# Token rows and their picking matrix on 128 partitions instead of 80, in a streaming encoder step

### What is the reference?

```python
        e = (jnp.take_along_axis(i1, top_c // PEER_TOPK, axis=-1) * N_KEYS
             + jnp.take_along_axis(i2, top_c % PEER_TOPK, axis=-1))
        g = jax.nn.softmax(top_s, axis=-1).astype(xb.dtype)
        h = jax.nn.gelu(jnp.einsum('thkd,td->thk', expert_u[e], xb), approximate=False)
        return jnp.einsum('thk,thkd->td', g * h, expert_v[e])
```

### Which lines change?

The tile of the token rows, its high and low part and the picking matrix get 128 partitions. Partitions 64 to 127 of the token rows are cleared by GpSimd first (the token rows 64 to 79 are written over afterwards), and VectorE waits for that. The picking matrix is copied from all 128 rows of the identity, whose rows 80 to 127 are zero in the columns used. The products at L1206 and L1207 so have 128 rows to sum over instead of 80; their columns and their number are the same.

```diff
-        x_own, x_norm, ada_g2 = sb("x_own", [OWN, D]), sb("x_norm", [OWN, D]), sb("ada_g2", [OWN, D])
+        x_own, x_all, ada_g2 = sb("x_own", [OWN, D]), sb("x_norm", [P, D]), sb("ada_g2", [OWN, D])
+        x_norm = x_all[0:OWN]
...
-        pick = sb("pick_tokens", [OWN, PART, GROUPS, QUAD], F32R)
+        pick = sb("pick_tokens", [P, PART, GROUPS, QUAD], F32R)
...
-        x_hi, x_lo = (sb(f"token_{n}", [OWN, D], F32R) for n in ("hi", "lo"))
+        x_hi, x_lo = (sb(f"token_{n}", [P, D], F32R) for n in ("hi", "lo"))
...
             def _(pool):
+                pool.memset(x_all[P // 2:P, :], 0.0).then_inc(cleared, 1)
+                pool.wait_ge(cleared, 1)
                 pool.memset(wide_w[:], 0.0).then_inc(zeroed, 1)
                 for i in range(GROUPS):
-                    op = pool.tensor_copy(pick[:, :, i, :], k["ident"][0:OWN, i * PART:(i + 1) * PART].unsqueeze(2).broadcast_to([OWN, PART, QUAD]))
+                    op = pool.tensor_copy(pick[:, :, i, :], k["ident"][:, i * PART:(i + 1) * PART].unsqueeze(2).broadcast_to([P, PART, QUAD]))
...
-                act.activation(x_hi[:], x_norm[:], ACT.Copy).then_inc(x_split, 1)
+                act.activation(x_hi[:], x_all[:], ACT.Copy).then_inc(x_split, 1)
...
+                dve.wait_ge(cleared, 1)
                 normed(0)
...
-                dve.tensor_tensor(x_lo[:], x_norm[:], x_hi[:].bitcast(F32), ALU.subtract).then_inc(x_split, 1)
+                dve.tensor_tensor(x_lo[:], x_all[:], x_hi[:].bitcast(F32), ALU.subtract).then_inc(x_split, 1)
```

More of the change, by code:

```diff
@@ L1066, in tail_stage @@
             c.sem(f"search_{n}") for n in ("step", "shifted", "exp", "found", "gate", "index"))
-        (pick_ready, zeroed, half_full, half_read, summed_up, gelu, weighed, widened, summed, copied, joined, added, done, square_done,
+        (pick_ready, cleared, zeroed, half_full, half_read, summed_up, gelu, weighed, widened, summed, copied, joined, added, done, square_done,
          last_root, stored) = (
-            c.sem(f"expert_{n}") for n in ("pick", "zeroed", "half_full", "half_read", "hidden", "gelu", "weighed", "widened", "summed",
+            c.sem(f"expert_{n}") for n in ("pick", "rows_cleared", "zeroed", "half_full", "half_read", "hidden", "gelu", "weighed", "widened", "summed",
                                            "copied", "joined", "added", "done", "square", "root", "stored"))
```

### Where does the old version spend its time?

How to read it: one execution, slowest core, us unless ns; L and a number is a source line. 1 busy time by engine, 2 the same in 40 slices (tenths; PEclk the granted TensorE clock), 3 DMA queues, 4 the chain that set the end, 5 groups by cost and what they waited for, 6 DMA issues and landing times. The chain is left out here.

```text
span 1637.8 us, 17000 instructions; the slowest of 8 cores (1609.9 to 1637.8 us)
## 1 busy us (share of the span) xinstructions
PE 1427.9 (87%) x7074; PEld 879.7 (54%) x7074; DVE 596.8 (36%) x1166; ACT 243.4 (15%) x283; POOL 324.6 (20%) x244
## 2 busy tenths in 40 slices
PE   6799986888889998989999899899968967968975
PEld 4377963456657796757776433336515613613621
DVE  3333343512122231212235311335734743743622
ACT  2122232311111221212223200110000000000001
POOL 0233400021212231212220000012233223223221
PEclk9788878899999998999999999997577579578568
DMA  9988538785756645676776999789989989999985
GB/s 291 309 253 266 174 104 247 247 270 208 285 204 245 224 134 181 231 250 235 265 260 196 317 300 318 270 288 332 335 293 340 346 286 341 353 307 338 339 294 221
DMA packets 103405, 438.09 MB, mean 267 GB/s; under 512 B 15848, under 2 KB 16112, under 8 KB 81840
## 3 DMA queue, kind: packets, MB, share of 16 engines
q1 hardware_dynamic: 71632, 260.73, 47.2%
q0 software_dynamic: 23040, 167.78, 30.0%
q10 hardware_dynamic: 8656, 8.48, 1.8%
HBM read 431.05 MB, written 5.90 MB: 267 GB/s over the span
## 5 line engine op out<-in xcount | busy, mean ns | idle before, releaser
L184 POOL TENSOR_TENSOR weight_lo<-weight_raw,weight_hi 128x1024 fp32r<-128x1024 f32 x66 | 158.5, 2411 | 599.4 <-ACT weight_hi L173 599.4
L173 ACT ACTIVATE weight_hi<-weight_raw 128x1024 fp32r<-128x1024 f32 x162 | 171.5, 1059 | 602.9 <-DMA weight_raw<-in_w_kv 174.9
L1206 PE MATMUL psum<-token_hi,pick_tokens 80*128 80x512 f32 x320 | 191.8, 599 | 8.7 <-DVE hidden L1485 8.7
L1207 PE MATMUL psum<-token_lo,pick_tokens 80*128 80x512 f32 x320 | 181.4, 567 | 0.0
L184 DVE TENSOR_TENSOR weight_lo<-weight_raw,weight_hi 128x1024 fp32r<-128x1024 f32 x96 | 124.8, 1306 | 137.8 <-ACT weight_hi L173 136.9
L1218 PE MATMUL psum<-expert_rows_low,group_weights 128*32 128x512 f32 x320 | 118.6, 709 | 61.6 <-DMA expert_rows_high<-in_expert_v,expert_index 28.0
L325 PE MATMUL psum<-xm_hi,weight_hi 128*128 128x264 f32 x800 | 166.9, 290 | 4.6 <-POOL weight_lo L184 2.7
L325 PE MATMUL psum<-xm_lo,weight_hi 128*128 128x264 f32 x800 | 164.8, 288 | 0.0
L235 PE MATMUL psum<-weight_raw,const_cond 128*32 128x512 f32 x768 | 134.4, 673 | 34.7 <-DMA weight_raw<-in_w_ada 34.5
L325 PE MATMUL psum<-xm_hi,weight_lo 128*128 128x264 f32 x800 | 164.5, 287 | 0.0
L325 PEld LDWEIGHTS psum<-xm_hi,weight_hi 128*128 128x128 f32 x800 | 126.3, 192 | 10.2 <-issue 6.8
(11 more groups left out here) (231 smaller groups left out, 1505.3 us busy)
## 6 DMA issues: line engine op xcount, KB each, us to landing
weight_raw<-in_w_ada SPq DMA_DIRECT2D x192, 512.0 KB, 8.1
weight_raw<-in_w_gate SPq DMA_DIRECT2D x64, 512.0 KB, 7.1
weight_raw<-in_w_kv SPq DMA_DIRECT2D x48, 512.0 KB, 6.2
weight_raw<-in_w_query_in SPq DMA_DIRECT2D x32, 512.0 KB, 7.5
weight_raw<-in_w_branch SPq DMA_DIRECT2D x32, 512.0 KB, 11.4
weight_raw<-in_w_out SPq DMA_DIRECT2D x32, 512.0 KB, 7.1
weight_raw<-in_w_peer_query SPq DMA_DIRECT2D x32, 512.0 KB, 5.4
weight_raw<-in_w_kv_first SPq DMA_DIRECT2D x16, 512.0 KB, 8.7
```

What stands on the lines that cost most here:

```text
L173: act.activation(self.hi[j % SPLIT][:], self.raw[:, n % RAW], ACT.Copy).then_inc(self.rounded, 1)
L184: eng.tensor_tensor(self.lo[j % SPLIT][:], self.raw[:, n % RAW], self.hi[j % SPLIT][:].bitcast(F32), ALU.subtract).then_inc(self.divided[w ...
L1206: pe.matmul(c.bank(b + q), lhs, x_hi[:, at], start=True, stop=False)
L1207: mm = pe.matmul(c.bank(b + q), lhs, x_lo[:, at], start=False, stop=True)
```

### What were the times without the change?

| | before |
|---|---|
| time, median of 3 runs (lowest to highest) | 1648.42 us (1644.17 to 1727.65) |
| profiled execution: its time / its span | 1639.63 us / 1637.8 us |
| spans of the eight cores | 1609.9 to 1637.8 us |
| PE busy | 1427.9 us (87%), mean granted clock 0.855 |
| DVE / ACT / POOL busy | 596.8 / 243.4 / 324.6 us |
| L1206, pick x x_hi, 320 matmuls | 191.8 us, mean 599 ns |
| L1207, pick x x_lo, 320 matmuls | 181.4 us, mean 567 ns |
| L1218, values, 640 matmuls | 118.6 + 113.5 us, mean 709 and 699 ns |
| L1485, one half dot on DVE, 160 in the two ring parts | mean 1221 ns |
| indirect gathers, queue q0 | 23040 packets, 167.78 MB, 30.0% of 16 engines' span |

### What happened to the run time?

The kernel now needs 0.91% less time.

The changed kernel takes 1629.99 us (median of 21 runs, 1613.30 to 1637.72) against 1645.30 us for the kernel before in the same rounds (21 runs, 1629.01 to 1727.65). The ratio is 0.9909 with a 95% interval of 0.9875 to 0.9943: 15 us faster, between 9 and 21 us. Some executions are longer, with a lower clock on the cores of one die; the ratios and their intervals leave them out, while the medians and ranges do not. The profiled execution has a time of 1615.69 us and spans from 1590.2 to 1613.8 us.

The account below looks back on a forecast made before the run. The prediction took TensorE's clock and the gather of expert rows to set the pace in turn; removing 16 us of DMA idle time at block ends gave 1648 - 16 = 1632 us, range 1618 to 1649.

Parts of the forecast that it names:

- the 80 occupied rows are why the clock falls: Spreading products on TensorE: 80 occupied rows lower the granted clock to 0.50, 0.435 us a matmul, 3.5 us an expert slot.
- it stays near 2.4 GHz on 128: Spreading products on 128 rows: clock near 2.4 GHz, so a slot costs TensorE 8 x 0.24 = 1.9 us.
- the dense load of all cores holds the clock down: Spreading products: clock stays at 0.50 for this other reason; with clearing or gather delays some 1655 us; slower: 0.03.
- the gather then sets the pace with 3.1 us a slot: Gather of expert rows: 1.05 MB per slot at 341 GB/s, 3.1 us, rules once TensorE needs 1.9 us.
- the faster products do not give back 0.4 us for each of 80 slots: Spreading stage: 0.4 us x 80 is not won, as values' products take half and DMA engines are mostly full already.
- the DMA engines' idle time at the blocks' ends: Gather standing still at each block's end with six row buffers full: 4.5 + 5 + 2 + 4.5 = 16 us to win.
- the clearing and the splits of the token rows are off the path or cost the same: First clearing on GpSimd, a few us, and two token-row splits of unchanged free size: off the path or equal cost.

### Why was the prediction right, and which term was too large?

The prediction was 1632 us, 16 us less than before, and 1629.99 us was measured, a ratio of 0.9909 (0.9875 to 0.9943), 15 us. The main cause: on 80 rows the clock of the spreading products fell to the 1.2 GHz level, so they ran slower than the gather (3.5 us against 3.1 us for the 128 experts of a slot), and the ring of row buffers was full at each block's end, where the DMA engines then had nothing to do. On 128 rows the products stay ahead of the gather and that idle time is gone. Two experiments show it. With the products alone put back on 80 rows and the rest of the change kept, the ratio to before is 1.0034 (0.9997 to 1.0072) and the clock 0.50 again. And with the kernel before relieved of half these products (the low part of the token rows left out), still on 80 rows, the same gain appears, 1630.59 us and ratio 0.9907 (0.9847 to 0.9967), though the clock stays at 0.55.

Point by point:

- The step that the 80 occupied rows are why the clock falls, and that it stays near 2.4 GHz on 128: right. A stretch that is mostly spreading went from a granted clock of 0.50 with 115 matmuls in 50 us to 0.99 with 143. It is not the whole rule: there are short falls in the changed kernel too (0.83 over 10 us of spreading, 0.69 over 10 us behind a block's end), and with half the matmuls left out the clock was 0.51 on 128 rows. The Trainium skill, "TensorE: Matmul & The Clock Gate", section "What's actually happening", states that the gate is set by how busy the engine has been and that a busy one gets 2.4 GHz. By that rule alone the spreading of the kernel before, busy for 50.00 of 50 us, would have been at the full level and the change would have brought nothing; the trace has 0.50 there, and the measurement decides. That the dense load of all cores holds the clock down, which the prediction named as its strongest way to a slower time, is out: with the same eight cores at work the mean granted clock lay at 0.855 to 0.887 on them before and at 0.942 to 0.951 in the changed kernel.
- Nothing but the clock made the products faster. Two of them start 0.24 us apart at the full level on 80 rows and 0.23 to 0.24 us on 128 (lines below), and the shortest load of the picking matrix took 186 ns in both traces. With this the trace agrees with the Trainium skill, "TensorE: Matmul & The Clock Gate", section "LDWEIGHTS (loading the stationary operand)", which states that the load goes by the columns and not by the rows summed over.

```profile
1095.16 0.39 PE L1207 MATMUL psum<-token_hi,pick_tokens 128*128 128x512 f32 x1
1095.39 0.40 PE L1208 MATMUL psum<-token_lo,pick_tokens 128*128 128x512 f32 x1
```

- The step that the gather then sets the pace with 3.1 us a slot: right. The DMA share is 0.99 to 1.00 from 1150 to 1550 us at 332 to 338 GB/s. Leaving half of the products out of the changed kernel as well left the stage as it was, 504.3 us against 503.4 us.
- The step that the faster products do not give back 0.4 us for each of 80 slots, but only the DMA engines' idle time at the blocks' ends, summed to 16 us from one core: the mechanism is right, and so is the kind of term. In the profiled executions the idle time went from 17.5 to 3.1 us a core (missing DMA share over 450 us of the stage, mean of the eight cores), so 14.4 us of it is gone. The stage became only 11.3 us shorter (514.7 to 503.4 us): with the engines full they moved 338 GB/s in the changed kernel and 341 GB/s before (rate over share in the same windows), 0.9%, which takes some 4 us back. Why full engines moved a little less is not shown. The sum had no term for this, and by it the 16 us are somewhat too large.
- That 15 us came out all the same is partly luck. The time is that of the slowest core, and it moved more than the mean core. The mean of the eight cores' spans has a median of 1622.8 us over the 25 runs of the kernel before that were taken in the rounds of its variants, and of 1609.9 us over 23 recorded runs of the changed one, 12.9 us less; the times of the same runs have medians 15.5 us apart. The prediction did not reckon with the difference between cores. The interval of the ratio, 9 to 21 us, holds all of these figures.
- What the gather hides was shown by taking half of the gathered bytes away in both kernels: then going from 80 to 128 rows is worth 40 us (1572.04 to 1532.18 us, median of four runs each) and not 15.
- The step that the clearing and the splits of the token rows are off the path or cost the same: right. The clearing took 1.80 us on GpSimd at 907 us, long before the spreading starts at 1095 us, and with the products back on 80 rows the rest of the change is worth between nothing and 0.7% more time.

### What carries over to other kernels?

When TensorE is busy all the time and yet reads a granted clock of 0.50, look at how many rows its matmuls sum over: filling them up with zeros cost here one clearing of 1.80 us and took the clock from 0.50 to 0.99. What that is worth is the time in which whatever sets the pace of the stage, here the DMA engines, had been left idle, 14 us here, and not the busy time that TensorE saves, 100 us. Giving TensorE less to do can bring the same: with half of these products left out on 80 rows the kernel gained the same 15 us at a clock of 0.55.

### What did the runs show of the hardware?

- TensorE's clock went to the 1.2 GHz level while the engine was busy without a gap (50.00 of 50 us) with matmuls over 80 rows, and not while it ran the same matmuls over 128.
- Over 96 rows, 16 of them zeros, both happened in one execution: core 1 had 1.00 at 1240 to 1260 us and 0.50 at 1500 to 1520 us, in the same code.
- Over 128 rows with half the matmuls (66 in 50 us against 143) it was at 0.51. So the number of rows and the number of matmuls both bear on it; where the border lies was not measured.
- At the low level the pace does not depend on the rows: 24 matmuls of 512 columns in 10 us over 96 rows at 0.50, and 115 in 50 us over 80 rows.
- A stop of 10 us in the issue of gathers cost no DMA time when gathers landed some 16 us after their issue, and a stop of 8.6 us cost some 5 us of it when they landed 7 to 8 us after it, because fewer were still under way.
